# Convolution taps of a decoder block: copied inside SBUF from the gated rows, instead of stored to memory and loaded back

### Which function is being tuned?

```python
def reference(x, c, w_ada, ..., ln2_b):
    mod = jax.nn.silu(c) @ w_ada + b_ada
    sh1, sc1, g1, sh2, sc2, g2 = jnp.split(mod, 6, axis=-1)

    h = layer_norm(x) * (1.0 + sc1[:, None]) + sh1[:, None]
    a_val, a_gate, u_pool, gate_a, gate_b = jnp.split(h @ w_in, [512, 1024, 1536, 2560], axis=-1)

    ya = a_val * jax.nn.sigmoid(a_gate)                  # the gated rows ("glu")
    ya = causal_dwconv(ya, w_dw_a, b_dw_a)               # 31 taps, 512 channels
    ya = jax.nn.silu(layer_norm(ya, ln_a_g, ln_a_b)) @ w_pw_a

    pooled = causal_multiscale_pool(u_pool)              # windows 2, 4, 8, 16
    yb = jnp.einsum("bsgc,gcd->bsgd", pooled, w_pool).reshape(bsz, s, 1024) * pool_scale

    merged = jax.nn.sigmoid(gate_a) * ya + jax.nn.sigmoid(gate_b) * yb
    x = layer_norm(ALPHA * x + g1[:, None] * (merged @ w_out), ln1_g, ln1_b)

    h = layer_norm(x) * (1.0 + sc2[:, None]) + sh2[:, None]
    v, gt = jnp.split(causal_dwconv(h @ w_up, w_dw_f, b_dw_f), 2, axis=-1)   # 3 taps
    return layer_norm(ALPHA * x + g2[:, None] * ((jax.nn.gelu(gt) * v) @ w_down), ln2_g, ln2_b)
```

### What does the change do?

The buffer in memory, its zero padding and the stores of the gated rows are gone. The tile of gated rows gets 16 more columns in front of each row, which VectorE fills from a small history tile at the start of each tile and saves for the next at its end. The taps are copied from the gated rows inside SBUF, four shifts of each chunk: the even token phase by SyncE's queue, into the even rows, the odd phase by ScalarE's queue, into the odd rows. Each copy reads 128 rows of 268 columns and writes 16 rows of 8 x 268 columns; the host permutes the input weights' columns within each block of 128 so that the channels stand where the convolution expects them. The squares, whose buffers overlap the gated rows, now wait for the taps instead of the stores.

```diff
@@ -84,7 +84,6 @@
     wsc_d = dmid("wsc", [66 * P, D], BF16)
     x1_d = dmid("x1", [S, D], F32)
     h2_d = dmid("h2", [S, D], BF16)
-    glu_d = dmid("glu", [8 * P, PAD + S // 2], BF16)
     grow_d = dmid("grow", [1, D], F32)
 
     es = ExitStack()
@@ -142,8 +141,9 @@
     DN_PARTS = ((0, 1), (1, 5), (5, 13), (13, 14), (14, 17), (17, 22))
     hT = [at("hT0", o_h0, [P, KC, T], BF16), at("hT1", o_h1, [P, KC, T], BF16)]
 
-    o_gs, o_r, o_y = take(4096), take(17280), take(8192)
-    glu = at("glu", o_gs, [P, 4, 2, HB], BF16)
+    o_gs, o_r, o_y = take(4352), take(17280), take(8192)
+    glu = at("glu", o_gs, [P, 4, 2, PAD + HB], BF16)
+    hist = sb("hist", [P, 4, 2, PAD], BF16)
     zT = at("zT", o_gs, [P, 4, T], BF16)
     taps = at("taps", o_r, [P, 32, 268], BF16)
     zp = at("zp", o_r, [P, 8, HB], BF16)
@@ -177,7 +177,6 @@
         return win2[c - 2][:, 0:T]
 
     identf = at("identf", o_s, [P, NTAB])
-    zeros = at("zeros", o_w, [P, 8, PAD], BF16)
     g1b = at("g1b", o_ln1, [P, D])
     s_rep = at("s_rep", o_ln1 + 4096, [P, KC, P], BF16)
     ada_a = at("ada_a", o_wout, [P, KC, KC, P], BF16)
@@ -199,9 +198,7 @@
     q_cast = sig("q_cast", 16)
     q_xr = [sig("q_xr%d" % i, 16) for i in range(NSUB)]
     q_x2 = [sig("q_x2_%d" % i, 16) for i in range(2)]
-    q_zero = sig("q_zero", 16)
-    q_glu = [sig("q_glu%d" % c, 16) for c in range(4)]
-    q_tap = [sig("q_tap%d" % c, 64) for c in range(4)]
+    q_tap = [sig("q_tap%d" % c, 128) for c in range(4)]
     q_x1 = [sig("q_x1_%d" % s, 16) for s in range(NSUB)]
     q_h2 = [sig("q_h2_%d" % i, 16) for i in range(2)]
     q_grow, q_gb, q_brow = sig("q_grow", 16), sig("q_gb", 16), sig("q_brow", 16)
@@ -227,7 +224,7 @@
 
     v_ones, v_wt, v_rep, v_mod, v_row, v_rg, v_fold = sig("v_ones", 1), sig("v_wt", 4), sig("v_rep", 1), sig("v_mod", 1), sig("v_row", 2), sig("v_rg", 1), sig("v_fold", 8)
     v_glu, v_var, v_z, v_pool, v_gate = sig("v_glu", 4), sig("v_var", 1), sig("v_z", 8), sig("v_pool", 4), sig("v_gate", 16)
-    v_sum = sig("v_sum", 8)
+    v_sum, v_hist = sig("v_sum", 8), sig("v_hist", 2)
     v_res, v_ln1, v_ap, v_ln2, v_ln0 = sig("v_res", 8), sig("v_ln1", 12), sig("v_ap", 8), sig("v_ln2", 12), sig("v_ln0", 12)
     v_nb0, v_nb2 = sig("v_nb0", 2), sig("v_nb2", 1)
     v_u1, v_u2 = sig("v_u1", 44), sig("v_u2", 44)
@@ -317,16 +314,15 @@
 
         def load_taps(it, c):
             if it == 0 and c == 0:
-                e.wait_ge(q_zero.sem, 16)
                 e.wait_ge(*t_mod.at(3, 0))
             if it > 0:
                 e.wait_ge(*t_conv.at(it - 1, c))
-            e.wait_ge(q_glu[c].sem, 16 * (it + 1))
+            if c == 0:
+                e.wait_ge(*v_hist.at(it, 0))
+            e.wait_ge(*v_glu.at(it, c))
             for j in range(4):
-                x0 = it * HB + PAD - 12 - j
-                e.dma_start(out=taps[32 * j:32 * j + 32, 8 * c:8 * c + 8, :],
-                            in_=glu_d[2 * c * P:(2 * c + 2) * P, x0:x0 + 268].rearrange("(g p) t -> p g t", g=8)).then_inc(
-                    q_tap[c].sem, 16)
+                e.dma_start(out=taps[32 * j:32 * j + 32:2, 8 * c:8 * c + 8, :],
+                            in_=glu[:, c, 0, 4 - j:272 - j]).then_inc(q_tap[c].sem, 16)
 
         def store_x1(it, s):
             r0 = it * T + s * P
@@ -348,8 +344,6 @@
         e.dma_start(out=cols[:, :], in_=cols_d).then_inc(q_cols.sem, 16)
         for s in range(NSUB):
             load_front(0, s)
-        e.wait_ge(*p_set.at(0, 1))
-        e.dma_start(out=glu_d[:, 0:PAD].rearrange("(c p) t -> p c t", p=P), in_=zeros[:, :, :]).then_inc(q_zero.sem, 16)
 
         for it in range(nt):
             if it == 1:
@@ -375,7 +369,7 @@
             if it > 0:
                 for s in range(NSUB):
                     if s == 0:
-                        e.wait_ge(q_tap[3].sem, 64 * (it + 1))
+                        e.wait_ge(q_tap[3].sem, 128 * (it + 1))
                     load_res(it - 1, s)
             if it == 1:
                 e.wait_ge(*v_fold.at(0, 7))
@@ -589,7 +583,7 @@
 
         def conv(it, c, b):
             e.wait_ge(*free[b])
-            e.wait_ge(q_tap[c].sem, 64 * (it + 1))
+            e.wait_ge(q_tap[c].sem, 128 * (it + 1))
             for h in range(2):
                 for q in range(4):
                     for g in range(4):
@@ -862,18 +856,25 @@
             if it == 0:
                 here = yb[:, 2 * c:2 * c + 2, :].rearrange("p h b -> p (h b)")
                 if c == 0:
+                    e.wait_ge(*v_hist.at(0, 1))
                     for k in range(4):
-                        e.wait_ge(q_glu[k].sem, 16)
+                        e.wait_ge(q_tap[k].sem, 128)
                 if c > 1:
                     e.wait_ge(*v_sum.at(0, 2 * c - 3))
                 e.activation(out=squared(0, c), in_=here, func=AF.Square)._wait_ge(
                     *a_conv.at(0, 2 * c + 1)).then_inc(a_sq.sem, 1)
 
-        def store_glu(it, c):
+        def odd_taps(it, c):
+            if it == 0 and c == 0:
+                e.wait_ge(*t_mod.at(3, 0))
+            if it > 0:
+                e.wait_ge(*t_conv.at(it - 1, c))
+            if c == 0:
+                e.wait_ge(*v_hist.at(it, 0))
             e.wait_ge(*v_glu.at(it, c))
-            e.dma_start(out=glu_d[2 * c * P:(2 * c + 2) * P, PAD + it * HB:PAD + (it + 1) * HB].rearrange(
-                "(p w) t -> p w t", w=2), in_=glu[:, c, :, :]).then_inc(
-                q_glu[c].sem, 16)
+            for j in range(4):
+                e.dma_start(out=taps[32 * j + 1:32 * j + 32:2, 8 * c:8 * c + 8, :],
+                            in_=glu[:, c, 1, 4 - j:272 - j]).then_inc(q_tap[c].sem, 16)
 
         def pool_in(it, g):
             if g == 0:
@@ -911,13 +912,13 @@
                 e.activation(out=sc[:, sig_slot[c], :], in_=ps[:, glu_pair[c][1], :], func=AF.Sigmoid)._wait_ge(
                     *t_a1.at(it, 2 * c + 1)).then_inc(a_sig.sem, 1)
                 if c > 0:
-                    store_glu(it, c - 1)
+                    odd_taps(it, c - 1)
                 if it == 1 and c == 0:
                     rstd0(2, 0)
                 if it == 1 and c > 0 and c < 3:
                     normalise(2, c - 1)
             pool_in(it, 0)
-            store_glu(it, 3)
+            odd_taps(it, 3)
             for g in range(1, 4):
                 pool_in(it, g)
             if 0 < it < last:
@@ -1099,7 +1100,7 @@
         def gate_glu(it, c):
             b = glu_pair[c][0]
             e.wait_ge(*a_sig.at(it, c))
-            e.tensor_tensor(out=glu[:, c, :, :], in0=by_phase(ps[:, b, :]), in1=by_phase(sc[:, sig_slot[c], :]),
+            e.tensor_tensor(out=glu[:, c, :, PAD:PAD + HB], in0=by_phase(ps[:, b, :]), in1=by_phase(sc[:, sig_slot[c], :]),
                             op=ALU.mult)._wait_ge(*t_a1.at(it, 2 * c)).then_inc(v_glu.sem, 1)
 
         def gate_products(it, j):
@@ -1171,6 +1172,11 @@
             mod_out(1, h, (A, B)[h][1])
         for it in range(nt):
             ahead = it + 1
+            if it == 0:
+                e.wait_ge(*p_set.at(0, 0))
+            else:
+                e.wait_ge(*v_hist.at(it - 1, 1))
+            e.tensor_copy(out=glu[:, :, :, 0:PAD], in_=hist[:, :, :, :])._wait_ge(*t_a1.at(it, 0)).then_inc(v_hist.sem, 1)
             gate_glu(it, 0)
             if it > 1:
                 mix_stats(it - 2, 3)
@@ -1189,6 +1195,10 @@
             if it == 1:
                 fold(0)
             gate_glu(it, 3)
+            if it < last:
+                e.wait_ge(*v_hist.at(it, 0))
+                e.tensor_copy(out=hist[:, :, :, :], in_=glu[:, :, :, HB:HB + PAD])._wait_ge(*v_glu.at(it, 3)).then_inc(
+                    v_hist.sem, 1)
             if it == 1:
                 fold(1)
             if 1 < it < last:
@@ -1372,13 +1382,15 @@
 
             for c in range(4):
                 here = yb[:, 2 * c:2 * c + 2, :].rearrange("p h b -> p (h b)")
-                if c == 0:
-                    for k in range(4):
-                        e.wait_ge(q_glu[k].sem, 16 * (it + 1))
+                if c < 2:
+                    if it < last:
+                        e.wait_ge(*v_hist.at(it, 1))
+                    e.wait_ge(q_tap[2 * c].sem, 128 * (it + 1))
+                    e.wait_ge(q_tap[2 * c + 1].sem, 128 * (it + 1))
                 e.tensor_tensor(out=squared(it, c), in0=here, in1=here, op=ALU.mult)._wait_ge(
                     *a_conv.at(it, 2 * c + 1)).then_inc(p_sq.sem, 1)
 
-        e.memset(zeros[:, :, :], 0.0).then_inc(p_set.sem, 1)
+        e.memset(hist[:, :, :, :], 0.0).then_inc(p_set.sem, 1)
         e.memset(eps_t[:, :], EPS).then_inc(p_set.sem, 1)
         e.memset(ub[:, :, 0:15], 0.0).then_inc(p_head.sem, 1)
         e.wait_ge(q_xr[0].sem, 16)
@@ -1411,7 +1422,7 @@
                 if it == 0 and g == 1:
 
                     for c in range(4):
-                        e.wait_ge(q_tap[c].sem, 64)
+                        e.wait_ge(q_tap[c].sem, 128)
                     load_in(8)
```

(5 more changed lines are left out.)

### What does the profiler show before the change?

How to read it: one execution, slowest core, us unless ns; L and a number is a source line. 1 busy time by engine, 2 the same in 40 slices (tenths; PEclk the granted TensorE clock), 3 DMA queues, 4 the chain that set the end, 5 groups by cost and what they waited for, 6 DMA issues and landing times.

```text
span 1641.9 us, 24843 instructions; the slowest of 8 cores (1632.4 to 1641.9 us)
## 1 busy us (share of the span) xinstructions
PE 1569.2 (96%) x8554; PEld 740.3 (45%) x8698; DVE 1235.8 (75%) x1775; ACT 864.2 (53%) x1655; POOL 573.5 (35%) x772
## 2 busy tenths in 40 slices
PE   2888899999999999999999999999999999999997
PEld 1434445454545444444444444444444444444443
DVE  2154787878778785898699698697796886985986
ACT  2365628282737364637637357275375374473650
POOL 1141444434343434427215234044053152241340
PEclk9999999999999999999999999999999999999999
DMA  9997656767675756998622212222112221122101
GB/s 177 160 188 191 166 155 131 181 129 179 132 178 126 178 128 157 220 193 204 193 90 91 64 60 83 77 77 71 72 70 71 90 90 52 64 90 65 65 1 64
DMA packets 128812, 196.04 MB, mean 119 GB/s; under 512 B 40112, under 2 KB 81328, under 8 KB 127152
## 3 DMA queue, kind: packets, MB, share of 16 engines
q1 hardware_dynamic: 107152, 151.71, 31.6%
q0 software_dynamic: 12832, 38.54, 15.2%
q10 hardware_dynamic: 8704, 4.20, 0.9%
HBM read 180.47 MB, written 56.14 MB: 144 GB/s over the span
## 4 chain that ended last, share of the span: by engine, by line
PE 76%; DMA 9%; DVE 6%; ACT 3%; issue 2%; SPq 2%; POOL 1%; DVEq 0%; ACTq 0%; POOLq 0%
PE ps L757 32%; PE ps L771 18%; PE ps L584 16%; PE ps L665 5%; PE ps L642 3%; DMA sb_xs<-x 2%; DMA glu<-sb_glu 2%; DMA sb_ada_b<-wada 2%; SPq L327 1%; DMA sb_win<-win 1%; DMA sb_taps<-glu 1%; ACT sb_xb L821 1%; DVE sb_xr L1060 1%; DVE sb_st L1035 1%; PE ps L651 1%
## 5 line engine op out<-in xcount | busy, mean ns | idle before, releaser
L757 PE MATMUL ps<-sb_hT,sb_wup 128*128 128x512 bf16 x2760 | 609.0, 380 | 3.0
L757 PEld LDWEIGHTS ps<-sb_hT,sb_wup 128*128 128x128 bf16 x2816 | 276.0, 98 | 334.5 <-issue 8.8
L584 PE MATMUL ps<-sb_hT,sb_win 128*128 128x512 bf16 x1752 | 396.1, 381 | 8.6 <-DMA sb_win<-win 2.5
L771 PE MATMUL ps<-sb_wdn,sb_gT 128*128 128x512 bf16 x1379 | 303.8, 379 | 2.1 <-POOL sb_gT L1474 0.6
L584 PEld LDWEIGHTS ps<-sb_hT,sb_win 128*128 128x128 bf16 x1792 | 174.3, 98 | 219.0 <-issue 10.4
L1474 POOL TENSOR_TENSOR sb_gT<-sb_yg,sb_sc 128x512 bf16<-128x512 f32 x176 | 224.1, 1275 | 46.5 <-ACT sb_yg L985 46.5
L771 PEld LDWEIGHTS ps<-sb_wdn,sb_gT 128*128 128x128 bf16 x1408 | 137.8, 98 | 166.8 <-issue 1.0
L1463 POOL TENSOR_TENSOR sb_mg<-sb_sc 128x512 bf16<-128x512 f32 x64 | 104.7, 1637 | 260.2 <-DVE sb_sc L1112 260.1
L999 ACT ACTIVATE sb_yg<-ps,sb_cols 128x512 f32<-128x512 f32 x176 | 137.7, 782 | 65.1 <-PE ps L757 64.8
L999 ACT ACTIVATE sb_sc<-ps,sb_cols 128x512 f32<-128x512 f32 x176 | 136.0, 773 | 42.0 <-PE ps L757 30.4
L1279 DVE SCALAR_TENSOR_TENSOR sb_sc<-ps,sb_cols,sb_sc 128x511 f32<-128x511 f32 x176 | 130.9, 744 | 27.4 <-ACT sb_stash L1002 26.4
(11 more groups left out here) (123 smaller groups left out, 1614.7 us busy)
## 6 DMA issues: line engine op xcount, KB each, us to landing
sb_xr<-x SPq DMA_DIRECT2D x64, 512.0 KB, 5.8
sb_xs<-x SPq DMA_DIRECT2D x60, 512.0 KB, 4.0
sb_taps<-glu SPq DMA_DIRECT2D x128, 134.0 KB, 5.6
x<-sb_xr SPq DMA_DIRECT2D x32, 512.0 KB, 3.4
out<-sb_xs SPq DMA_DIRECT2D x31, 512.0 KB, 2.6
wsc<-wff POOLq DMA_DIRECT2D x21, 512.0 KB, 6.7
sb_win<-win POOLq DMA_DIRECT2D x14, 512.0 KB, 34.3
sb_wup<-wsc SPq DMA_DIRECT2D x14, 512.0 KB, 12.8
```

Source lines behind the costliest of these rows:

```text
L584: mm = e.matmul(ps[:, b, :], lhsT=win[:, k, kc, :], rhs=hT[it % 2][:, kc, :], start=(kc == 0), stop=(kc == KC - 1))
L757: mm = e.matmul(ps[:, b, :], lhsT=wup[n][:, w, kc, :], rhs=hT[0][:, kc, :], start=(kc == 0), stop=(kc == KC - 1))
L771: mm = e.matmul(ps[:, b, :], lhsT=gT[:, n, s * P:(s + 1) * P], rhs=wdn[:, n, h * 512:(h + 1) * 512], start=(n == 0), stop=(n == NFF - 1))
```

### How fast was the old version?

| | |
|---|---|
| times of 3 runs | 1669.6, 1639.52, 1655.05 us; median 1655.05 us |
| profiled execution | 1643.45 us; span of its slowest core 1641.9 us |
| busy share of the span | TensorE 96%, VectorE 75%, ScalarE 53%, GpSimd 35% |
| granted TensorE clock, mean of the cores | 0.989 to 0.996 |
| first loop, second loop | about 0 to 680 us, 680 to 1642 us |
| DMA queue of SyncE (q1) | 151.71 MB, 31.6% of 16 engines' span |
| DMA queue of ScalarE (q10), the gated rows' stores | 4.20 MB, 0.9% |
| tap loads | 128 issues, median 5.6 us to landing |

### Did it help?

New time over old: 1.011, so slower.

The kernel after took 1661.71 us in the median of 14 runs, the kernel before 1643.11 us in the median of 14 runs made beside them: a ratio of 1.011, 95% interval 1.0086 to 1.0135. The change makes the kernel slower by 1.1%. The 1655.05 us from which the prediction started was the median of three scattered runs; the loss is measured against the larger set.

The account below looks back on a forecast made before the run. TensorE, busy 96% of the span, was taken as the bound. Gains of 5 us (first tile), 1 to 2 (second) and 3 (tap waits) sum to 9 to 10, less 1 for backlog: 1655.05 to 1646 us, range 1626 to 1662.

Parts of the forecast that it names:

- First tile: First token-mixing tile: last taps arrive 5 us sooner rather than 12, weights and rest of the tile move up: 5 us gained.
- Second tile: Second tile: SyncE passes its taps sooner and so reaches the output weights sooner, 1 to 2 us gained.
- Waits for taps in the later tiles: TensorE's tap waits of 10.2 us, about 6 in the first tile; the other 4 mostly vanish: 3 us gained.
- What ScalarE pays: ScalarE issues sixteen copies per tile instead of four stores: 12 x 0.52 = 6.2 us more, mostly in gaps awaiting projections.
- the slack: Last normalisation ends at 415.41, transposes begin at 416.41, so 1.0 us of delay on ScalarE is free.
- What it took off for all this: 1 us subtracted from the gain for tiles where ScalarE's backlog is longer.
- Its own strongest way to the other side: Late gating, ScalarE backlog: transposes or convolution wait 5 us in seven tiles, about 1,690 us; slower by over 2%: 0.04.

### Why was the prediction wrong: sixteen issues hold ScalarE for 10.4 us, in front of the sigmoids and the pooling inputs?

The prediction expected the kernel to become about 9 us faster; it became 1.1% slower (1661.71 against 1643.11 us). That 1661.71 us still lies inside its range of 1626 to 1662 us is luck: the range was set around a starting time of 1655.05 us, which was 12 us above the median of the larger set, and the change went the other way.

**The main cause.** In the kernel after, ScalarE issues sixteen copies per tile, 0.63 us each in the median. They start only when VectorE has gated the first chunk, take 10.4 us in one stretch of 11.1 us, and stand in front of the last two sigmoids and of the copies that read the pooling projections out of PSUM. In the fifth tile the second of these comes 11.1 us behind the first issue instead of 6.4 us. From there, and from the gating that waits for the late sigmoids, the delay runs through VectorE's pooled products and GpSimd's window sums and squares to VectorE's column sums and the statistics. There TensorE waits up to 2.1 us in each tile from the second on, 14.6 us in all on the slowest core, and 5.0 us at the transposes for rows that ScalarE normalised late. Together a tile takes 83.2 us instead of 79.8 us, 20.6 us over the six tiles from the second statistics to the eighth; the first tile's gain of 7 us does not cover that, and the kernel is slower by 1.1%.

Three runs bear this out. Tiny DMAs issued by ScalarE in the kernel before, which held it for 10.6 us per tile, made a tile take 83.9 us with nothing else changed. The kernel after with both phases in one copy and four issues per tile on ScalarE took 80.2 us per tile, and its total did not differ from the kernel before (0.9983, interval 0.9956 to 1.0011). With the last eight of ScalarE's sixteen issues moved to SyncE the pooling inputs were on time (6.3 us), but the issues that stayed held the last two sigmoids and VectorE gated late. TensorE then waited 5.9 us at the statistics, 7.3 us for taps that SyncE delivered late (means from the second to the eighth statistics), and a tile still took 82.4 us.

**Waits and clock.** Between the second and the eighth statistics TensorE's idle time rose from 2.2 to 17.7 us in the mean of the cores: 12.1 us at the statistics (0.3 us before) and 5.4 us at the transposes (none before), while 1.7 us for taps went away. That is 15.5 of the 20.6 us. The rest goes with the lower clock, as far as the traces show it: behind the wait of 2.13 us in the fifth tile the granted clock was 0.66 over 5 us, and on the slowest core the three intervals in which it averaged 1.00 took 82.6 to 83.5 us, the three with 0.98 took 84.0 to 84.9 us. In the kernel before it was 1.00 in all six.

**First tile: right, somewhat small.** The prediction expected 5 us from taps that no longer wait for a store to land, and from input weights that are issued behind them. Measured at the first statistics, 7.0 us (87.2 to 80.2 us, mean of the cores). On the slowest core GpSimd issued these weights 4.8 us sooner (74.11 instead of 78.92 us), TensorE's waits for taps fell from 6.2 to 2.6 us, and from 66 to 80 us its granted clock was 1.00 instead of 0.76.

**Second tile: no more gain.** It expected 1 to 2 us from output weights that are loaded sooner. From the first to the second statistics it is 96.7 us instead of 96.2, and TensorE still waits for the scaled output weights (2.0 us instead of 1.4 on the slowest core).

**Waits for taps in the later tiles: right as a mechanism, sized too large.** It expected 3 us in all. The waits of TensorE for taps, 190 us on, were 0 to 2.8 us per core before, 1.7 us in the mean, and are gone in the kernel after.

**What ScalarE pays: the step that failed.** The prediction counted 12 x 0.52 = 6.2 us of additional issues, put most of them into gaps in which ScalarE waits for projections, and took off 1 us for the whole run. Three things were wrong in it. An issue of a copy takes 0.63 us and not the 0.52 us of the store, so a tile has 10.4 us of issues instead of 2.1, 8.3 us more. The large gaps of ScalarE, 6.1 and 2.9 us in front of the first two sigmoids, lie ahead of the first gating, and a copy can't be issued before it; what comes behind has gaps of 1 to 2 us, while each block takes 2.5 to 2.7 us. And the slack was measured at the transposes only (1.0 us), not along the ways from the pooling inputs and the gating over GpSimd and VectorE to the statistics. What it took off for all this was 1 us; it cost 20.6 us from the second statistics to the eighth. Its own strongest way to the other side, to which it gave little chance, was a backlog on ScalarE because the gating is late, with 5 us in each of seven tiles at the transposes or the convolution. The backlog is what happened, with 3.4 us in six tiles, and most of the wait lay at the statistics, which that sentence did not name.

**Copies inside SBUF: not the cause, and not a gain beyond the first tile.** A copy that lands without a store ahead of it starts sooner, but it is issued more slowly than a load (0.61 against 0.45 us on SyncE) and, with both phases in it, lands in 7 to 9 us instead of 5.6. With SyncE alone issuing sixteen of them, TensorE's wait at the statistics went to 0.7 us in all, but the taps came late (7.7 us of waits between the second and the eighth statistics, 1.7 us before) and a tile took 81.0 us. The Trainium skill, DMA: Bandwidth & Descriptors, section Rules for kernel authors, says that spreading DMAs over several issuing engines brings no bandwidth and saves issue time alone. No run here measured the bandwidth by itself. What the trace shows is the issue time: sixteen of a tile's thirty-two issues, 10.4 us, were kept off SyncE and put on ScalarE, which had none to spare, and the copies landed in 5.3 us in the median from either queue.

**What stays open.** The kernel with tiny DMAs lost 0.7 us more per tile than the kernel after, and no run says why. Nor does a run show why the granted clock fell behind some of the waits of 2.1 us and not behind others. Both phases in one copy was run only as a measurement of time: it lays the channels out in another order than the convolution needs. The Trainium skill, DMA: Bandwidth & Descriptors, section Rules for kernel authors, warns that an access pattern that steps whole partitions in a dimension other than the first mis-addresses in SBUF; no run here tried one.

### What carries over to other kernels?

Before DMA issues are put on a computing engine, read in its timeline where the data for them become ready, and what that engine does from that moment on: idle time ahead of it does not count, and behind it each issue (0.45 to 0.63 us in the median here) holds the engine. Then follow the delayed instructions through the other engines to TensorE; the slack of one consumer says nothing of the slack of the next, and once it is used up the loss can grow faster than the delay: with tiny DMAs, 2.2 us more of issues cost 2.9 us more per tile, 1.7 us of them in longer waits, and the granted clock fell from 1.00 to 0.98 to 0.99 with them. A round trip through memory that nobody waits for is worth leaving alone; here little but the first tile waited for it.

### What did the runs show of the hardware?

- The time of an issue did not follow the bytes: a copy of 67 KB inside SBUF took 0.61 us on SyncE and 0.63 us on ScalarE, one of 134 KB 0.62 to 0.65 us, a load of 134 KB from memory 0.451 us, the store of 128 KB 0.52 us, and a DMA of 0.5 KB 0.45 us (all medians).
- Copies inside SBUF were no faster to land than loads from memory: 5.3 us for 67 KB with both queues at it, 7.0 us for 134 KB from SyncE alone, against 5.6 us for a load of 134 KB.
- Behind a wait of TensorE of 2.13 us the granted clock was 0.66 over 5 us; in the same stretch of the kernel before, without the wait, it was 1.00. It did not follow each wait: behind one of 2.12 us, in the fourth tile of the same core, the interval to the next statistics had a mean of 1.00.
